# Router logits from unnormalised sums inside the output projection, and sorted token tiles gathered from plain rows

## The diff under test

`project_out` takes over the logits. For each token tile, once its sum is in `h`, TensorE turns the raw (unnormalised) tile and multiplies it by router weights into which the gain has been multiplied; the 36 results are then scaled by 1/rms and the bias is added. This work is interleaved with the projection of the next tile. `norm_into` ahead of the experts is gone. In `moe`, ScalarE scales `h` to `xn`, which is stored to DRAM in token order. VectorE computes each pair's slot as before, then which token belongs to each slot (bf16 one-hot factors, eight small matmuls), and GpSimd gathers each tile of 128 sorted rows by that table. The evacuation to `xs` is shared by ScalarE (low halves) and VectorE (high halves). The weights of the fifth expert are loaded earlier.

```diff
 def project_out(b, layer, w, w_in, y, scratch):
...
-            for n in range(2):
-                for i in range(NT):
-                    for k in range(KD // 2 * n, KD):
-                        last = nc.tensor.matmul(b.bank[4 * n + i][:, :], ...)
-                    last.then_inc(made, 1)
+            def turn(i, n):
+                pe.wait_ge(added, 2 * i + n + 1)
...
+                for q in range(4):
+                    last = nc.tensor.transpose(b.bank[2 + n][:, P * q:P * q + P],
+                                               b.h[:, i, 512 * n + P * q:512 * n + P * q + P], b.ident[:, :])
+            def score(i, n):
+                pe.wait_ge(evac_high if n else evac_low, i + 1)
+                for k in range(4 * n, 4 * n + 4):
+                    last = nc.tensor.matmul(b.bank[4 + i][:, 0:NW], hT[:, k, :], router[:, k, :],
+                                            start=(k == 0), stop=(k == KD - 1))
+            for i in range(NT):
+                project(i, 0, range(KD)).then_inc(made, 1)
+                if i:
+                    turn(i - 1, 1)
+                project(i, 1, range(KD // 2, KD - 2))
+                if i:
+                    score(i - 1, 0)
+                    score(i - 1, 1)
+                turn(i, 0)
+                project(i, 1, range(KD - 2, KD)).then_inc(made, 1)
+            pe.wait_ge(added, 2 * NT)
+            score(NT - 1, 0)
+            turn(NT - 1, 1)
+            score(NT - 1, 1)
...
+                nc.vector.scalar_tensor_tensor(b.logits[:, i, :], b.bank[4 + i][:, 0:NW], b.rstd[:, i:i + 1],
+                                               route_bias[:, :], ALU.mult, ALU.add)
 def moe(b, layer):
...
-        norm_into(b, tag, PAR_AT["norm_ffn"] + 8 * layer, xn, hT, first_loads)
             @block.sync
-                sp.wait_ge(sorted_, 16 * 2 * NT)
-                for n in range(8):
-                    sp.dma_start(staged[n], x_rows[P * n:P * n + P, :]).then_inc(tile_in[n], 16)
+                for i in range(NT):
+                    sp.wait_ge(scaled, i + 1)
+                    sp.dma_start(x_rows[P * i:P * i + P, :], xn[:, i, :]).then_inc(x_out, 16)
+                sp.wait_ge(x_out, 16 * NT)
+                sp.dma_start(last_gate, gate).then_inc(arrived[IN_RING][0], 16)
+                sp.dma_start(last_up, up).then_inc(arrived[IN_RING][1], 16)
             @block.gpsimd
-                pool.wait_ge(rows_known, 2)
-                        nc.gpsimd.indirect_dma_start(x_rows, bass.IndirectOffsetOnAxis(slot, 0), xn[:, i, :], None)...
+                pool.wait_ge(x_out, 16 * NT)
+                pool.wait_ge(x_known, 1)
+                for n in range(8):
+                    if n >= len(stages):                     # 6 stages
+                        pool.wait_ge(turned_tile, 2 * (n - len(stages)) + 2)
+                    nc.gpsimd.indirect_dma_start(staged[n], None, x_rows[:, :],
+                                                 bass.IndirectOffsetOnAxis(x_from[:, n:n + 1], 0))...
             @block.tensor
+                pe.wait_ge(lined_up, 1)
+                for n in range(2 * NT):
+                    last = nc.tensor.matmul(b.bank[0][:, 320:336], in_lo[:, n, :], in_hi[:, n, :, :]...)
+                last.then_inc(traced, 1)
                 for n in range(8):
+                    if n == 3:
+                        pe.wait_ge(placed, 1)
+                        ... the eight matmuls of L1466 ...
                     pe.wait_ge(tile_in[n], 16)
...
+                        if n >= 3:
+                            pe.wait_ge(high_taken if half else low_taken, n - 2)
             @block.vector          # between the slots and the window table
+                link(V.tensor_tensor(reaches, rows_of(slots[:, :], 8), each(tops, 8), ALU.is_ge))
+                link(V.reduce_sum(hi[:, :], reaches, AX.X))
+                V.tensor_tensor(is_hi, rows_of(hi[:, :], 8), each(windows[:, 0:8], 8), ALU.is_equal)
+                link(V.scalar_tensor_tensor(lo[:, :], hi[:, :], -float(P), slots[:, :], ALU.mult, ALU.add))
+                V.tensor_scalar(in_hi[:, :, 0, :], is_hi, token_in_tile, None, ALU.mult)
+                V.tensor_tensor(in_hi[:, :, 1, :], is_hi, rows_of(token_tile, 8), ALU.mult)
+                link(V.tensor_tensor(in_lo, rows_of(lo[:, :], P), each(line_ids, P), ALU.is_equal))
+                dve.sem_inc(lined_up, 1)
...
+                dve.wait_ge(traced, 1)
+                link(V.reduce_sum(x_from_f[:, :], b.bank[0][:, 320:336]..., AX.X))
+                V.tensor_copy(x_from[:, :], x_from_f[:, :]).then_inc(x_known, 1)
...
                 for n in range(8):
-                    for half in range(2):
-                        V.tensor_tensor(xs[:, 4 * half:4 * half + 4, P * n:P * n + P], ...).then_inc(evacuated, 1)
+                    V.tensor_tensor(xs[:, 4:KD, P * n:P * n + P], ...).then_inc(high_taken, 1)
             @block.scalar
+                for i in range(NT):
+                    nc.scalar.activation(xn[:, i, :], b.h[:, i, :], ACT.Copy, scale=b.rstd[:, i:i + 1]).then_inc(scaled, 1)
...
+                for n in range(8):
+                    act.wait_ge(turned_tile, 2 * n + 1)
+                    for q in range(4):
+                        last = nc.scalar.activation(xs[:, q, P * n:P * n + P], b.bank[2 + 2 * n % 6][:, P * q:P * q + P],
+                                                    ACT.Copy, scale=gains[:, q:q + 1])
+                    last.then_inc(low_taken, 1)
```

More of the change, by code:

```diff
@@ L35 @@
 BIG = 1e30
+NW = GROUPS + E
 SUB = 32
@@ L1241, in project_out_early, with project_out @@
             b.nc.tensor.matmul(b.bank[4 + i][:, :], y(k)[:, P * i:P * i + P], w[:, 1, k, :], start=(k == 0), stop=False)
[L1244 to L1251, removed]
+def project_out(b, layer, w, w_in, y, scratch):
+    nc, d = b.nc, b.dram
+    waste, hT = scratch[:, 0:D], scratch[:, D:2 * D].rearrange("p (k t) -> p k t", k=KD)
+    gain = PAR_AT["router_gain"] + KD * layer
+    with ExitStack() as ctx:
+        router, route_bias = b.sb(ctx, f"router{layer}", [P, KD, NW]), b.sb(ctx, f"route_bias{layer}", [P, NW])
+        block = ctx.enter_context(nc.Block())
+        made, added, squared, mean, root = (b.sem(f"out_{x}") for x in ("made", "added", "squared", "mean", "root"))
+        router_in, router_ready, scored = (b.sem(f"out_{x}") for x in ("router_in", "router_ready", "scored"))
+        turned, evac_low, evac_high = (b.sem(f"out_{x}") for x in ("turned", "evac_low", "evac_high"))
         @block.sync
         def _(sp):
+            for name, c, width in (("moe_w_group", 0, GROUPS), ("moe_w_router", GROUPS, E)):
+                sp.dma_start(router[:, :, c:c + width],
+                             d[name][layer].rearrange("(k p) n -> p k n", p=P)).then_inc(router_in, 16)
+            for name, c, width in (("moe_b_group", 0, GROUPS), ("moe_b_router", GROUPS, E)):
+                sp.dma_start(route_bias[:, c:c + width],
+                             d[name][layer].rearrange("(o n) -> o n", o=1).broadcast_to([P, width])).then_inc(router_in, 16)
             first_experts(b, sp, layer)
@@ L1258, in _, with project @@
         def _(pe):
-            pe.wait_ge(w_in, 32)
-            for n in range(2):
-                for i in range(NT):
-                    for k in range(KD // 2 * n, KD):
-                        last = nc.tensor.matmul(b.bank[4 * n + i][:, :], y(k)[:, P * i:P * i + P], w[:, n, k, :],
-                                                start=(k == 0), stop=(k == KD - 1))
-                    last.then_inc(made, 1)
+            def project(i, n, ks):
+                for k in ks:
+                    last = nc.tensor.matmul(b.bank[4 + i if n else i % 2][:, :], y(k)[:, P * i:P * i + P], w[:, n, k, :],
+                                            start=(k == 0), stop=(k == KD - 1))
+                return last
@@ new lines, in turn @@
+            def turn(i, n):
+                pe.wait_ge(added, 2 * i + n + 1)
+                if i:
+                    pe.wait_ge(evac_high if n else evac_low, i)
+                for q in range(4):
+                    last = nc.tensor.transpose(b.bank[2 + n][:, P * q:P * q + P],
+                                               b.h[:, i, 512 * n + P * q:512 * n + P * q + P], b.ident[:, :])
+                last.then_inc(turned, 1)
+            def score(i, n):
+                pe.wait_ge(evac_high if n else evac_low, i + 1)
+                for k in range(4 * n, 4 * n + 4):
+                    last = nc.tensor.matmul(b.bank[4 + i][:, 0:NW], hT[:, k, :], router[:, k, :],
+                                            start=(k == 0), stop=(k == KD - 1))
+                if n:
+                    last.then_inc(scored, 1)
@@ L1267, in _ @@
+            pe.wait_ge(added, 2 * NT)
+            score(NT - 1, 0)
+            turn(NT - 1, 1)
+            score(NT - 1, 1)
         @block.vector
         def _(dve):
[L1269 to L1273, removed]
+            link = b.link(dve, "dve_steps")
```

(130 more changed lines are left out.)

99 lines of the change are left out of this document (51 added, 48 removed).

## The program it belongs to

```python
mix = jnp.matmul(jnp.concatenate([ya, yb], axis=-1), ev_w_out[j])
h = h + mix
x = _rms(h, norm_ffn[layer])            # h * rsqrt(mean(h*h) + eps) * g
grp = x @ w_group + b_group             # 4 columns; softmax, top 1
fine = x @ w_router + b_router          # 32 columns; top 2 inside the chosen group
y = sum over the two chosen e of gate_e * (silu(x @ w_gate[e]) * (x @ w_up[e])) @ w_down[e]
h = h + y
```

## Baseline

| what | value |
|---|---|
| median of three runs | 1503.82 us |
| profiled execution, its own time / span in the trace | 1501.22 us / 1499.5 us |
| busy, share of span: TensorE, VectorE, ScalarE, GpSimd | 81%, 36%, 17%, 9% |
| granted TensorE clock, mean | 0.924 of full speed |
| output projection of layer 0 / 1, TensorE from-to | 416.7 to 458.2 / 1130.2 to 1171.6 us |
| from there to the first expert's copy (L1691), layer 0 / 1 | 518.4 / 1230.5 us |
| one output-projection matmul record (L1263), full clock | spaced 0.43 us, two records per matmul |
| VectorE, 128x128 / 128x512 / 128x1024 routing operation | 0.29 / 0.69 / 1.22 us |
| ScalarE copy of 128x128 / 128x512 from PSUM | 0.28 / 0.59 us |
| GpSimd, one indirect DMA (L1436), spacing | 1.26 us, landing 4.2 us after issue (median) |

### One profiled run, no edit

The page is one execution under the profiler, slowest core; times in us unless marked ns, Lnnn a source line. Parts: engine busy times, 40 slices in busy tenths (PEclk is TensorE's granted clock), DMA queues, the critical chain, the costliest instruction groups (busy, mean ns, idle before and its releaser), DMA issues. The chain is left out here.

```text
span 1499.5 us, 21540 instructions
## 1 busy us (share of the span) xinstructions
PE 1217.2 (81%) x9082; PEld 755.6 (50%) x9082; DVE 543.1 (36%) x1059; ACT 259.3 (17%) x436; POOL 137.0 (9%) x197
## 2 busy tenths in 40 slices
PE   5999999995795599787729999999879559877770
PEld 3445445895542476555514444545654347655550
DVE  2367532437514622111144334721451462111114
ACT  2342113213102000000023136102320200000001
POOL 0000000000000222212110000000000022212210
PEclk9999999995798699999959999999999869999995
DMA  4312221003080799999851211220308079999974
GB/s 156 112 47 78 101 70 15 2 2 114 1 336 5 308 386 416 414 416 416 335 195 68 80 56 56 71 70 16 109 4 335 6 309 400 415 417 416 416 320 185
DMA packets 100018, 287.62 MB, mean 192 GB/s; under 512 B 36361, under 2 KB 37488, under 8 KB 83538
## 3 DMA queue, kind: packets, MB, share of 16 engines
q1 hardware_dynamic: 91794, 269.43, 46.5%
q0 software_dynamic: 7552, 16.80, 2.9%
q10 hardware_dynamic: 576, 0.02, 0.0%
HBM read 264.97 MB, written 29.62 MB: 196 GB/s over the span
## 5 line engine op out<-in xcount | busy, mean ns | idle before, releaser
L1717 PE MATMUL psum<-ring,moe_spare 128*64 128x128 f32 x3328 | 211.6, 282 | 65.5 <-issue 51.8
L1717 PEld LDWEIGHTS psum<-ring,moe_spare 128*64 128x64 f32 x3328 | 191.2, 142 | 109.1 <-issue 82.8
L2030 PE MATMUL psum<-ring,w_odd 128*128 128x512 f32 x448 | 192.6, 592 | 0.0
L483 PE MATMUL psum<-ring,w_even 128*128 128x512 f32 x416 | 179.4, 593 | 1.6 <-PEq L234 1.0
L2030 PEld LDWEIGHTS psum<-ring,w_odd 128*128 128x128 f32 x448 | 85.0, 190 | 106.7 <-issue 106.7
L483 PEld LDWEIGHTS psum<-ring,w_even 128*128 128x128 f32 x416 | 78.9, 190 | 100.5 <-issue 99.7
L1727 PE MATMUL psum<-ring,moe_spare 128*64 128x512 f32 x416 | 98.3, 593 | 2.7 <-DVE moe_spare L1793 2.7
L1780 ACT ACTIVATE moe_spare<-psum 128x128 f32<-128x128 f32 x62 | 17.2, 278 | 415.6 <-PE psum L1717 415.6
L1677 POOL DMA_INDIRECT moe_y_rows<-moe_hT,moe_dest x62 | 61.0, 984 | 165.3 <-DVE moe_hT L1804 165.3
L1804 DVE COPY moe_hT<-psum 128x512 f32<-128x512 f32 x62 | 42.9, 692 | 90.1 <-PE psum L1727 90.1
L1793 DVE COPY moe_spare<-psum 128x128 f32<-128x128 f32 x64 | 18.7, 292 | 154.7 <-PE psum L1722 154.7
(11 more groups left out here) (533 smaller groups left out, 1559.2 us busy)
## 6 DMA issues: line engine op xcount, KB each, us to landing
ring<-in_moe_w_gate SPq DMA_DIRECT2D x52, 1024.0 KB, 23.8
ring<-in_moe_w_up SPq DMA_DIRECT2D x52, 1024.0 KB, 23.2
ring<-in_moe_w_down SPq DMA_DIRECT2D x52, 1024.0 KB, 23.4
w_odd<-in_od_w_in SPq DMA_DIRECT2D x8, 2048.0 KB, 8.8
w_even<-in_ev_w_in SPq DMA_DIRECT2D x7, 2048.0 KB, 8.2
moe_xn<-in_moe_w_gate SPq DMA_DIRECT2D x12, 1024.0 KB, 24.2
moe_xn<-in_moe_w_up SPq DMA_DIRECT2D x12, 1024.0 KB, 23.9
moe_last_down<-in_moe_w_down SPq DMA_DIRECT2D x12, 1024.0 KB, 23.3
```

The lines of the kernel that those rows point to most:

```text
L483: last = nc.tensor.matmul(bank, w[:, k, P * jj:P * jj + P], m.hT[:, k, :], start=(k == 0), stop=(k == KD - 1))
L1717: last = nc.tensor.matmul(bank[WIN * f:WIN * f + WIN, 0:P], x[:, k, :], w[:, k, P * f:P * f + P], start=(k == 0), stop=(k == KD - 1))
L2030: last = nc.tensor.matmul(bank, w[:, k, P * j:P * j + P], m.hT[:, k, :], start=(k == 0), stop=(k == KD - 1))
```

## Timing with the edit

The kernel now needs 1.1% less time.

| what | before | after |
|---|---|---|
| median of four runs each | 1506.12 us (1500.54 to 1512.71) | 1485.8 us (1483.66 to 1495.44) |
| ratio of the times | 1 | 0.9887, 95% interval 0.9857 to 0.9917 |
| span of the profiled execution | 1499.5 us | 1482.1 us |
| records of TensorE / VectorE | 9082 / 1059 | 9186 / 1067 |
| DRAM written | 29.62 MB | 25.43 MB |

The span fell by 17.4 us. To find where, cut the path of each layer at the same five events in both traces: the first projection matmul, the first routing operation (`gmax`), the first destination matmul, the first gate operation (`gsum`), and GpSimd's first expert copy.

A forecast was written before the change was run, and what follows sets the result against it. Only the path from the projection to the second block's barrier was taken to count, as experts wait on it. Layer gains of 4.0 and 2.7 us, near 7 of 1503.8, gave a forecast of 1496.5 us, range 1490 to 1503.

The forecast's parts named there:

- The experts only start and end earlier: Expert stage of each layer: weights keep DMA at 414 GB/s, nothing changes there, so it shifts by what routing gains.
- the fifth expert's earlier load: Expert weights: loading the fifth expert earlier was said to add nothing to the gain of near 7 us.
- the sum: Total over both layers: gains of 4.0 and 2.7 us, near 7 us of 1503.8.
- Logits inside the projection: Projection's last sum to start of choosing: choosing begins near 474 instead of 477.35 us, 3.4 us gained.
- The interleaved turns and router matmuls: Output projection on TensorE: 0.12 us for each of 16 router records, about 2.9 us added a tile.
- VectorE's added work for the slot table: Routing up to the destination matmuls: slot inversion adds 2.7 us, late id copies 0.6, joint sums save 0.9.
- the late identifier copies: Routing on VectorE: the id copies, made later, were charged 0.6 us.
- Evacuation: Destination matmuls to gates: from 16.6 and 15.3 us to about 13.6, giving 3.0 and 1.7 us.
- TensorE's transposes become the pace: Evacuation: VectorE takes 8 halves instead of 16, three tiles wait turned, so transposes set about 13.6 us.
- the gather is hidden behind VectorE: Routing: VectorE alone paces it, so the gather is hidden as the scatter was; no size given.
- The slower case of the prediction: Interleaved work at 6 us a tile, gathers 3 us late: about 5 us lost a layer, 1513 us; slower 0.08.

## Review

### Why the prediction was wrong

The forecast was 1496.5 us, which is 7.3 us below 1503.8, though its terms add up to 6.7. The kernel takes 1485.8 us, a ratio of 0.9887, against a kernel before that has a median of 1506.1 us over four runs. The direction and the place were right; one term was sized wrong by a factor of almost three.

- The experts only start and end earlier, with no change in their length: right in layer 0, nearly right in layer 1. The expert stage loads weights at 414 GB/s in both traces, and from first copy to first fetch of results it took 237.70 us before and 237.59 after in layer 0, 239.38 and 238.16 in layer 1. So what routing gains reaches the end: the routing path of both layers shrank by 17.7 us, the span by 17.4, with shifts of 1 to 2 us elsewhere that cancel. The 1.2 us of layer 1 recurs: the kernels with the gather took 238.1 to 239.3 us there and those with the scatter 239.4 to 240.3, so it may come from the fifth expert's earlier load, which the sum put at nothing; no run took that load alone.
- Logits inside the projection, forecast 3.4 us a layer: measured 4.46 and 3.94, with the same scheme put alone into the old kernel 3.5 and 3.95. The interleaved turns and router matmuls cost 2.6 us a tile instead of the 2.9 assumed (token tiles came 12.9 us apart, 24 projection records are 10.3), and no stall appeared. From the last sum to the start of choosing it took 5.7 us, as forecast. Small miss.
- VectorE's added work for the slot table, forecast 2.4 us a layer: measured 2.24 and 2.04. The sum was right, one of its terms was not: 0.6 us was charged for the late identifier copies, and with them moved in the old kernel that stretch stayed at 22.11 and 22.17 us, against 22.05 and 22.22.
- Evacuation, from the first destination matmul to the gates, forecast to fall from 16.6 and 15.3 us to about 13.6 because "TensorE's transposes become the pace": this is the step that failed. It fell to 9.2 in both layers, 13.6 us saved in all where 4.7 were forecast; those 8.9 us are most of the 11.0 us by which the path was missed. The transposes do set the pace at the end, as VectorE waits 0.2 us for TensorE before each of its last three evacuations; what was wrong is their price. The prediction gives no working for 13.6. With the destination matmuls at their old 3.65 us it leaves 2.0 us for each of the five tiles still to be turned. That is near the 1.75 us a tile of the old kernel's first transposes (16 in 3.50 us, at the low clock but for the end). The old kernel's later ones took 1.25 us a tile (32 in 4.98 us), which was VectorE's and the reload's pace and not TensorE's. In the changed kernel a tile takes 0.9 us at a granted clock of 1.00, the destination matmuls take 1.99 us instead of 3.65, and eight evacuations 5.6 us instead of sixteen in 11.2. So the term stands near the price of the low clock, and nothing in it says that turning three tiles early, while VectorE still computes the destinations, raises the clock for what follows.
- That the gather is hidden behind VectorE, as the scatter was, came true. But the gather also replaces the reload, which was not hidden, and the sum has no term for that: in layer 0 of the old kernel the reload was issued 1.0 us after the destination matmuls began, and TensorE waited for it before nearly every tile.
- The slower case of the prediction (6 us a tile for the interleaved work, gathers late by 3 us, for 1513 us) did not occur. Its own terms add up to a loss of 8 to 10 us a layer and not of 5: three tiles at 3.1 us more, and 3 us, less the 4.0 and 2.7 gained.

The main cause of the measured outcome is that the stretch from the destination matmuls to the gates became 7.5 and 6.1 us shorter, 13.6 of the 17.7 us; the logits give 8.4, of which 4.3 go to VectorE's added work. That shortening is a combination, and in the runs no kernel that lacks one part comes near it. With the evacuation shared between ScalarE and VectorE in the old kernel, the stretch from destination matmuls to gates stayed at 16.5 and 15.8 us, because reloaded tiles arrived 1.28 us apart at over 400 GB/s. With the old kernel's TensorE fed with useless matmuls up to the destination matmuls, which then took 1.99 us, it stayed at 17.1 and 15.9, as the first transpose waited for the reload. With the gather and one engine evacuating it was 14.6 and 13.0. With the gather and sharing but all tiles turned after the destination matmuls it was 14.5 and 14.5; the same with TensorE kept busy by useless matmuls, 11.6 and 11.2; with everything, 9.2. The logits alone, put into the old kernel, shortened the path by 5.9 us of the 17.7; in the times that is a ratio of 0.9982, with an interval (0.9959 to 1.0004) that includes no change. Each of these lengths is from one profiled execution. So three bounds lay on top of each other: the reload's bandwidth, one engine's evacuations, and TensorE at its low clock. The gather moves the read of the rows under VectorE's destination work, the sharing halves the second, and the early turns remove both work and the slow clock from the end.

In the old kernel the granted clock was 0.50 during the destination matmuls, after 15.8 us in which TensorE waited for VectorE. The Trainium skill, page "TensorE: Matmul & The Clock Gate", section "What's actually happening", says that the throttled clock is the default and that activity releases it; this case's traces agree, as the added matmuls alone brought the destination matmuls from 3.65 to 1.91 us. The same page, in "Part 4: PE-mode transpose", says, with times of 128x128 bf16 transposes, that the high clock does not engage for the transpose mode. Here the clock did rise: in the changed kernel TensorE ran nothing but float32 transposes from 489.78 to 495.4 us, and the granted clock rose from 0.50 to 1.00 in that stretch, so the measurement decides against that sentence for the transposes of this kernel.

What stays open: how the 5.3 to 5.4 us of the early turns would split on every run. Kept at the high clock by useless matmuls, the kernel that turns all tiles late regains 3.0 and 3.3 us of them. With VectorE evacuating alone, the same early turns failed to raise the clock before layer 0's destination matmuls (3.48 us at 0.50) and raised it in layer 1 (1.88 us). Part of the spread of the changed kernel's times, 1483.7 to 1495.4 us, may come from this, and its slowest run has the lowest mean clock (0.920, the others 0.929 to 0.931). But 1.6 us a layer is little of 11.8, and the old kernel's four runs spread by 12.2 us without any early turns; that was not tested.

### What to carry to other kernels

Before pricing the removal of one bound of a stage, write down what every other engine and the DMA would need for it: a row spaced evenly under a saturated neighbour shows the neighbour's pace, not its own. Where a computed order must be applied to data, store the data plainly early and gather it by the inverted table. The move then overlaps the rest of the index arithmetic, while a scatter followed by a reload puts its second half at the end; the price here was 2.0 to 2.2 us more of VectorE a layer. And give an idle TensorE the part of its later work that is already possible, as this shortens the end by the work and often by the clock too: the clock rose in time in three of the four stretches traced with early turns.

### What the runs showed of the hardware

- The indirect gathers of 512 KB from DRAM were issued 1.25 us apart once under way and landed 5.9 us after issue (median of the eight of layer 0), beside VectorE's unbroken routing work; the scatters of the same size had landed after 4.2 us (median of layer 0).
- Fifteen 128x512 float32 matmuls, run by an otherwise idle TensorE beside scatter and routing, left VectorE's routing unchanged (22.02 and 22.21 us against 22.05 and 22.22).
- In that kernel the granted clock was 1.00 at the destination matmuls, fell while TensorE then waited 2.87 us for the reload, and was 0.50 through the next 5.4 us, in which TensorE ran transposes without a gap.
- In the fully fed expert stage a single core moved 414 GB/s. The Trainium skill, page "DMA: Bandwidth & Descriptors", section "Measured (HBM→SBUF, 128 partitions, SWDGE, issued from GpSimd)", has 425 GB/s for transfers of 16 MB; this stage, with 1 MB transfers issued from SyncE and several under way, comes close to it.
